# Two guest matrices one expert earlier in a weight ring, and conditioning sums at other places in a transformer block

## The diff under test

It does five things.

- `GUESTS`: each guest's item stands three places, that is one expert, earlier in the list (ahead of gate 24 and gate 28, in place of gate 25 and gate 29). TensorE uses it where it did.
- "ada_sum" 5 and its use come at unit 7, behind its projection, in place of unit 8; 6 comes before scores 0 in place of after them; 7 before the rotation of unit 10 and the scores; 8 behind the first half of the Fourier projection, before scores 8; 9 before the channel step of the Fourier part in place of after the out products. Additions stay where they are, but for their place among the steps of one unit.
- "tr" of unit u - 1 follows its rotation directly, before the scores and before the second half of the projection.
- "turn_out" 1 comes before `attend2(13)`.
- The waits of `fourier_seq_pe` and `turn_out2_pe` on `ada_used` become 10, and sum 9 loses two waits of its own that its old place needed.

```diff
--- before.py
+++ after.py
@@ -115,7 +115,7 @@
 CHUNKS1 = ["qb", "kb", "vb", "qa", "ka", "va"]
 
 
-GUESTS = {3 * e + 2: g for e, g in UNITS.items()}
+GUESTS = {3 * e - 1: g for e, g in UNITS.items()}
 
 
 def plan_items():
@@ -2009,7 +2009,7 @@
         def fourier_seq_pe():
 
             nc.tensor.wait_ge(fourier_steps, FA_C)
-            nc.tensor.wait_ge(ada_used, 9)
+            nc.tensor.wait_ge(ada_used, 10)
             for b in range(2):
                 n = 0
                 for t in range(T):
@@ -2181,7 +2181,7 @@
             pe = nc.tensor
             src, nh = out2_rows(g)
             pe.wait_ge(a2_o, g + 1)
-            pe.wait_ge(ada_used, 10 if g else 9)
+            pe.wait_ge(ada_used, 10)
             if g:
                 pe.wait_ge(on_act, 4 + g)
             for k in range(nh):
@@ -2232,9 +2232,13 @@
         def steps2():
             for u in range(8):
                 yield "proj", (u, (0, 1))
+                if u == 7:
+                    yield "ada_sum", 5
                 if 2 <= u < 4:
                     yield "turn_x", u - 2
                 yield "sum", u
+                if u == 7:
+                    yield "ada_use", 5
                 if u >= 2:
                     yield "ada_add", 1
                 if u == 3:
@@ -2245,47 +2249,40 @@
                     yield "ada_add", 1
                 if u >= 2:
                     yield "tr", u - 2
-            for u in range(8, 12):
-                s = 2 * (u - 9)
-                yield "proj", (u, (0,))
+            for u in range(8, 14):
+                wide = u < 12
+                s = 2 * (u - 9) if wide else u - 6
+                yield "proj", (u, (0,) if wide else (0, 1))
+                if u in (9, 11):
+                    yield "ada_sum", u // 2 + 2
+                    yield "ada_use", u // 2 + 2
                 if u == 8:
                     yield "tr", 6
                 yield "rope", u - 1
+                yield "tr", u - 1
                 if u > 8:
                     yield from attend2(s)
-                if u != 10:
-                    yield "ada_sum", (u + 3) // 2
-                yield "ada_add", 2
-                if u != 10:
-                    yield "ada_use", (u + 3) // 2
-                yield "proj", (u, (1,))
-                yield "tr", u - 1
+                yield "ada_add", 2 if wide else 1
+                if wide:
+                    yield "proj", (u, (1,))
                 yield "sum", u
-                yield "ada_add", 1
+                yield "ada_add", 1 if wide else 2
                 yield "gain", u
-                if u > 8:
+                if wide and u > 8:
                     yield from attend2(s + 1)
-                yield "ada_add", 2 if u == 8 else 1
-            for u in range(12, 14):
-                yield "proj", (u, (0, 1))
-                yield "rope", u - 1
-                *first, last = attend2(u - 6)
-                yield from first
-                yield "tr", u - 1
-                yield last
-                yield "ada_add", 1
-                yield "sum", u
-                yield "ada_add", 2
-                yield "gain", u
+                if wide:
+                    yield "ada_add", 2 if u == 8 else 1
             yield "fourier_proj", 0
+            yield "ada_sum", 8
+            yield "ada_use", 8
             yield from attend2(8)
-            yield "ada_sum", 8
             yield "ada_add", 3
-            yield "ada_use", 8
             yield "fourier_proj", 1
             yield from attend2(9)
             yield "ada_add", 3
             yield "fourier_first", 0
+            yield "ada_sum", 9
+            yield "ada_use", 9
             yield "fourier_chan", 0
             yield from attend2(10)
             yield "turn_out", 0
@@ -2295,10 +2292,8 @@
             yield "out_mm", (0, 0, 0)
             yield from attend2(12)
             yield "out_mm", (0, 0, 1)
-            yield "ada_sum", 9
-            yield "ada_use", 9
+            yield "turn_out", 1
             yield from attend2(13)
-            yield "turn_out", 1
             yield "out_mm", ("fourier", 0, 0)
             yield "out_mm", ("fourier", 0, 1)
             yield "out_mm", (0, 1, 0)
@@ -2327,10 +2322,8 @@
                         h2["tr_pe"](i, [(ada_used, summed)])
                         turned += 1
                 elif what == "ada_sum":
-                    pe.wait_ge(h2["put"], turned)
-                    if i == 9:
-                        pe.wait_ge(fourier_steps, FY_C)
-                        pe.wait_ge(on_act, 5)
+                    if turned:
+                        pe.wait_ge(h2["put"], turned)
                     ada_sum_pe(i, TR)
                     summed = i + 1
                 elif what == "fourier_proj":
```

## What the kernel has to compute

```
block 1:   attention (forgetting + dilated), then a mixture of 32 experts (each w_gate, w_up: 1024x512, w_down: 512x1024)
block 2:   params = silu(c) @ ada_w + ada_b          # six rows of 1024 per layer: shift, scale, gate, twice
           h  = rmsnorm(x) * (1 + scale) + shift
           q, k, v, f = split(h @ attn_w_in)         # 6 heads of differential attention, 4 Fourier groups
           kc, vc     = split(ctx_normed @ attn_w_in[k and v columns])
           x += gate * (concat(attention, fft2(f)) @ attn_w_out)
           then a mixture of 16 experts (each 1024x1024 gate, up, down; 32 tokens each)
block 3:   a gated short convolution in place of the attention, and again 16 experts
```

## Baseline

| | |
|---|---|
| time of three runs, median (lowest to highest) | 1999.55 us (1997.39 to 2000.08) |
| profiled execution: its time, its span | 1999.55 us, 1997.7 us |
| TensorE busy with matmuls | 1511.4 us (76%) |
| VectorE, ScalarE, GpSimd busy | 24%, 12%, 4% |
| moved by DMA | 717.34 MB, mean 359 GB/s |
| chain of waits, by what it consists of | DMA 52%, TensorE 34%, VectorE 5% |

### Profiler output for the unedited kernel

How to read it: one execution, slowest core, us unless ns; L and a number is a source line. 1 busy time by engine, 2 the same in 40 slices (tenths; PEclk the granted TensorE clock), 3 DMA queues, 4 the chain that set the end, 5 groups by cost and what they waited for, 6 DMA issues and landing times.

```text
span 1997.7 us, 28334 instructions
## 1 busy us (share of the span) xinstructions
PE 1511.4 (76%) x12460; PEld 844.2 (42%) x12460; DVE 481.9 (24%) x963; ACT 248.4 (12%) x605; POOL 83.0 (4%) x92
## 2 busy tenths in 40 slices
PE   7998797877688898897666667565997766667655
PEld 3455443444254353555423324223875433424322
DVE  3774321111112058843000000003543000000000
ACT  2222211111211122331000000001001000000000
POOL 1210000000000023100000000000000000000000
PEclk9998899888899999897878888877997877888778
DMA  9542699999999996466999999999984999999997
GB/s 363 199 181 84 230 404 421 423 421 422 422 416 417 414 334 254 165 251 249 418 425 420 419 424 421 419 422 401 347 327 165 424 420 419 423 420 420 422 420 320
DMA packets 122630, 717.34 MB, mean 359 GB/s; under 512 B 5904, under 2 KB 10512, under 8 KB 97808
## 3 DMA queue, kind: packets, MB, share of 16 engines
q1 hardware_dynamic: 121376, 713.24, 87.8%
q10 hardware_dynamic: 1136, 2.36, 0.3%
HBM read 714.54 MB, written 1.05 MB: 358 GB/s over the span
## 4 chain that ended last, share of the span: by engine, by line
DMA 52%; PE 34%; DVE 5%; issue 4%; POOL 2%; ACT 2%; SPq 0%; ACTq 0%; DVEq 0%; POOLq 0%
DMA ring<-in_moe_w_down 27%; DMA ring<-in_w_down 13%; DMA ring<-in_moe_w_up 10%; PE bank L1589 5%; PE bank L2449 4%; PE bank L481 4%; PE bank L1451 3%; PE bank L1541 3%; PE bank L1535 2%; PE bank L921 1%; PE bank L952 1%; PE bank L2211 1%; POOL small L273 1%; PE bank L1615 1%; DMA ring<-in_attn_w_in 1%
## 5 line engine op out<-in xcount | busy, mean ns | idle before, releaser
L1541 PE MATMUL bank<-ring,arena 128*32 128x256 f32 x3968 | 296.9, 454 | 152.2 <-DMA ring<-in_moe_w_up 94.0
L1589 PE MATMUL bank<-ring,arena 128*32 128x256 f32 x3008 | 250.4, 490 | 176.2 <-DMA ring<-in_moe_w_down 139.2
L1541 PEld LDWEIGHTS bank<-ring,arena 128*32 128x32 f32 x3968 | 146.4, 126 | 282.1 <-issue 111.4
L1589 PEld LDWEIGHTS bank<-ring,arena 128*32 128x32 f32 x3008 | 119.9, 135 | 294.3 <-issue 178.6
L1535 PE MATMUL bank<-ring,arena 128*32 128x512 f32 x1024 | 138.4, 662 | 44.7 <-DMA ring<-in_w_up 27.3
L481 PE MATMUL bank<-ring,hT 128*128 128x512 f32 (+1 forms) x352 | 154.7, 590 | 2.0 <-DVE hT L342 1.6
L1661 DVE TENSOR_TENSOR arena<-arena,bank 128x128 f32<-128x128 f32 (+1 forms) x64 | 22.7, 355 | 499.9 <-PE bank L1541 496.6
L1451 PE MATMUL bank<-arena,xn 128*128 128x128 f32 x512 | 126.6, 410 | 2.7 <-DVE arena L1483 2.7
L1451 PEld LDWEIGHTS bank<-arena,xn 128*128 128x128 f32 x512 | 123.6, 336 | 7.4 <-issue 4.3
L1615 PE MATMUL bank<-arena 32*128 32x256 f32 x1024 | 93.8, 436 | 16.3 <-PE bank L1615 10.6
L481 PEld LDWEIGHTS bank<-ring,hT 128*128 128x128 f32 x352 | 66.9, 197 | 71.8 <-issue 68.8
(11 more groups left out here) (283 smaller groups left out, 1303.7 us busy)
## 6 DMA issues: line engine op xcount, KB each, us to landing
ring<-in_moe_w_down SPq DMA_DIRECT2D x64, 2048.0 KB, 26.4
ring<-in_moe_w_gate SPq DMA_DIRECT2D x62, 2048.0 KB, 24.3
ring<-in_moe_w_up SPq DMA_DIRECT2D x62, 2048.0 KB, 26.7
ring<-in_w_gate SPq DMA_DIRECT2D x32, 2048.0 KB, 22.6
ring<-in_w_up SPq DMA_DIRECT2D x32, 2048.0 KB, 24.3
ring<-in_w_down SPq DMA_DIRECT2D x30, 2048.0 KB, 26.1
ring<-in_ada_w SPq DMA_DIRECT2D x24, 2048.0 KB, 13.2
ring<-in_attn_w_in SPq DMA_DIRECT2D x8, 2048.0 KB, 19.1
```

What stands on the lines that cost most here:

```text
L1541: last = nc.tensor.matmul(GU[up][32 * j:32 * j + 32, 0:QW], xgT[:, x + kk, a:a + C], w[:, kq, j * QW:(j + 1) * QW], start=(kk == 0), stop= ...
L1589: last = nc.tensor.matmul(z_bank(M)[32 * j:32 * j + 32, 0:QW], act_s[:, b, q * C:(q + 1) * C], w[:, kq, j * QW:(j + 1) * QW], start=(kk == ...
```

## Timing with the edit

The edit cost 1.7% of the run time.

| | before | after |
|---|---|---|
| median of four runs (lowest to highest) | 1998.47 us (1997.35 to 2000.08) | 2031.61 us (2028.95 to 2035.74) |
| ratio, 95% interval | | 1.0167 [1.0145, 1.019] |
| profiled execution: its time, its span | 1999.55, 1997.7 us | 2033.48, 2031.7 us |
| mean granted clock | 0.870 | 0.872 |

What follows compares the result with a forecast made beforehand. The prediction took the weight transfers of the DMA engines to bound the mixtures, and TensorE's stands to count in block 2. 1999.55 + 23.1 (guests) + 8.9 (block 2) gave 2031.6, rounded 2032 us, range 2014 to 2038.

Steps and rivals of the forecast that it cites:

- The queue runs dry behind two transfers: At each guest, two queued transfers cover 10.14 us of the 19.47 us until the units end; 11.6 us lost.
- part 1: Guest matrices loaded one expert earlier: the dry queue at both guests costs 23.1 us, bounds 20 to 26.
- 7.3 us for the landing of a transfer into an empty queue: Down 24, issued into the empty queue when the units end, lands 7.3 us later; the same at down 28.
- The engines are full again within a transfer: Behind each guest's gap the DMA engines are soon full again; nothing behind wins the loss back.
- The first guest starts later because it stands ahead of down 23, no loss: Down 23 lands one transfer later, at 584.4, but the guest's own transfer is no longer behind it: no loss.
- Unit 7 and 8, +0.5: Block 2: the 3.33 us wait for sum 5's use only changes its name, transposes now waiting for the rotation; 0.5 us lost.
- Units 10 to 12, +4.5: Block 2: sum 7 waits for the 24th addition, unit 11's transposes for the rotation; 3.8 and 0.7, together 4.5 us.
- Sum 9, +3.9 (5.3 - 1.4): Block 2, Fourier part: sum 9 waits for the last additions, scores 10 start 5.3 us later, 1.4 got back; net 3.9.
- Part 2 in all: Conditioning sums of block 2 at other places: 8.9 us slower in all, between 4.9 faster and 12 slower.
- B: Rival: the queue runs dry at the guests, but block 2 gains 4.9 us; 2018 us, chance 0.20.
- C: Rival: the queue doesn't run dry or the loss is caught up, and block 2 loses; 2008 us, chance 0.08.
- D: Rival: faster, DMA engines never stop and sums leave TensorE's waits; 1993.4 us, turning point four transfers, chance 0.06.

Runs made afterwards that it cites:

- the steps from one to three places: Kernel before with only the guests moved one, two or three places earlier in the list: ratios 1.0031, 1.0058 and 1.0123.
- the guests alone: Kernel before with only the guests' items moved one expert earlier, block 2 as before: 2026.46 us, ratio 1.0123.
- block 2 alone: Kernel before with only block 2 reordered, the guests at their old place: 2006.63 us, ratio 1.0034.
- sum 7 alone: Kernel before with only sum 7 and its use moved before the rotation of unit 10 and scores 4: ratio 1.0008, +1.6 us.
- the transposes alone: Kernel before with only the transposes of unit u - 1 moved directly behind its rotation, all sums at old places: ratio 1.0036, +7.2 us.
- The kernel with four: Kernel before with the guests one place earlier, behind up 24 and up 28, so four transfers cover the wait: ratio 1.0031, 6.2 us slower.
- the kernel with all sums moved: Kernel before with all five sums of block 2 moved, transposes and guests at their old places: ratio 1.0012, +2.3 us.
- the control with half the unit matmuls: Kernel before, guests at their old place, with the second half of each guest unit's matmuls left out: 2002.1 us, ratio 1.0011.
- with three transfers behind: Kernel before with the guests two places earlier, behind gate 24 and gate 28, block 2 as before: ratio 1.0058, 11.6 us slower.

## Review

### Why the prediction was right, and where its steps missed

The forecast was 2032 us, measured were 2031.61. That closeness is in part luck: the forecast added 32.0 us to a base of 1999.55, the kernel became 33.1 us slower than 1998.47, and within the 32.0 several steps missed in opposite directions. Both mechanisms, the dry queue and TensorE's stands in block 2, are the ones forecast. Point by point:

- **The queue runs dry behind two transfers.** Right, shown by SyncE's queue, by the two empty stretches and by the steps from one to three places.
- **The size of part 1.** 23.1 us, measured 24.6 (21 to 28). Three terms were off, not all in one direction, in the kernel with both parts. The prediction took the slower of two cases of the earlier trace rows for the start of the units, 19.47 us from landing to their end; in the profile of after both guests had the fast one, 590.73 + 14.00 - 586.73 = 18.0 (its lower bound said 18.04). In the profile of the guests alone it was the slow one, 19.65. So the case differs between executions, with the granted clock at the down product. The prediction took the first case because a wait of 2.99 us stands before it; the wait alone doesn't decide, as the last section shows.
- **7.3 us for the landing of a transfer into an empty queue.** Too small: down 24 and down 28 landed 8.0 and 7.9 us after their issue. Behind each of them five more are issued within 4.6 us, where the transfer of the earlier trace rows, issued at 893.22, had the next one 4.07 us behind it; whether that is the cause stays open. So for each guest it was 18.0 + 8.1 - 15.2 = 10.9 us. For a transfer that GpSimd issues, the Trainium skill (DMA: Bandwidth & Descriptors, Anatomy of one DMA) gives about 2.0 us fixed beside the bytes at 436 GB/s, 6.8 us for 2 MB as an estimate from that page; these transfers are SyncE's, and the trace is 1.2 us above that.
- **"The engines are full again within a transfer", nothing lost behind the gap.** Missed: the next three transfers took 16.0 and 15.9 us in place of 15.2, 1.5 us for both guests. The forecast waits of 7 us of TensorE for the down matrix behind the gaps were 3.43 and 3.37.
- **The first guest starts later because it stands ahead of down 23, no loss.** Right: down 23 is computed 7.4 us later, 5.1 of them the guest ahead of it and 2.1 from before. From there to down 31 one transfer fewer is left, so this is no loss.
- **Unit 7 and 8, +0.5.** Too high. Scores 0 start at +0.7 after and at -2.1 with block 2 alone, but sum 6 now stands ahead of them; the half projection behind both, where the two orders meet again, starts at -0.3 and -3.1. The working hid two larger terms: sum 5's move gains 3.4 to 4.8 us by itself, and the transposes' move takes most of it. The step said "the wait has only changed its name"; that two edits with opposite signs stood behind the name was not priced. Nor were the moves of sums 6 and 8, which the prediction puts at nothing without a reason; no timing here prices them.
- **Units 10 to 12, +4.5.** Measured: scores 4 at +5.3, scores 6 at +6.4, the Fourier projection at +4.1, and from the half projection just named to the Fourier projection +4.4, with block 2 alone +4.7. The size was right; the split was not. 3.8 was put down to sum 7 with the use, rotation and transposes of unit 10 behind it, and 0.7 to the transposes of unit 11. The single moves show the reverse: sum 7 alone reaches the Fourier projection with +0.5, the transposes alone with +5.3, of which 1.8 are there at scores 0 already.
- **Sum 9, +3.9 (5.3 - 1.4).** Scores 10 come 8.3 - 4.1 = 4.2 later, 1.9 is given back, 2.3 remains; timed alone 2.8. The mechanism is the one forecast (the stand of 6.07 ahead of L411), its size was put too high: from the channel step to scores 10 it took 885.89 - 883.15 = 2.74 us where 3.29 had been carried over from the earlier trace rows, sum 9 began some 0.3 earlier than assumed, and 0.5 more is given back.
- **Part 2 in all.** 8.9 predicted, 6.8 (4 to 9) measured with this part alone. Its excess of 2.1 and the shortfall of 1.5 in part 1 nearly cancel, so the total is closer than its terms; that is luck. Most of the excess is sum 9's.
- **The rivals.** B (block 2 gains) and C (the queue holds) are ruled out by the two parts alone. D put its turning point at four transfers behind down 23. The kernel with four is still 6.2 us slower than before, so the point lies above four. In the order of before six stand behind down 23, the guest among them, and the share stays full. The Trainium skill's advice to issue a transfer early and wait for it late (same page, Rules for kernel authors), which the prediction named for D, is not borne out by this ring: each place earlier made the kernel slower.

Open remain why the kernel with all sums moved is some 2 us slower than the single timings of sums 5, 7 and 9 add up to (the intervals overlap, and sums 6 and 8 were not timed alone), and why the control with half the unit matmuls was 2.2 us slower.

### What to carry to other kernels

In a ring of slots that is filled in strict order, count what stands behind the item that waits for the longest-held slot: their transfer times must cover the hold, the work ahead of it and a whole exposed landing, here more than four of 5.07 us. An early issue is only free as long as this holds. When a block is reordered, price each moved statement alone, by what stands behind it on its engine: a gain (sum 5) and a loss (the transposes) can hide in one unchanged total, and the kernel with the gain alone, 0.2% faster than before in two timings, is the better one.

### What the hardware showed unexpectedly

- **A queue holds less than its transfers at a landing.** When down 23 had landed, gate 25 and up 25 were outstanding, 4.19 MB. The engines then moved some 3.3 us at 434 GB/s and 5 us at 272, 1.4 + 1.4 = 2.8 MB, before the share fell to 0.01: a third of the two was already there, and by 595 us, 8.3 us after the landing, the queue was empty, where two whole transfers would have taken 10.1. The loss isn't changed by it, since it is counted from landing to landing. The Trainium skill (DMA: Bandwidth & Descriptors, Queues, rings and completion order) says that each DMA engine takes its own descriptors in ring order, and that a transfer is spread over up to 16 of them, with no order of completion between transfers. The 2.8 MB left fit that.
- **A transfer of 2048 KB into an empty queue lands 7.3 us after its issue with the next 4.07 us behind it, and 7.6 to 9.0 us behind a gap, with four or five more issued soon after it.** These are 8.0 and 7.9 us in the kernel with both parts and with three transfers behind, 7.8 twice with the guests alone, 9.0 and 7.6 with four behind. In a full queue one lands every 5.07.
- **The same 32 matmuls of the down product took 1.93 us at a granted clock of 1.00, and 3.58 to 3.64 at 0.50 to 0.53.** The two levels are 2.4 and 1.2 GHz. The length of the wait just ahead does not tell which one comes: in the kernel before, the product behind a wait of 2.96 us ran at the upper level. Its row and stretch, and then the stretches at 586.73 and 612.87 of after (the granted clock is the third figure from the end):

```profile
549.37 1.93 PE L1589 MATMUL bank<-ring,arena 128*32 128x256 f32 x32 [2.96 <-DMA ring<-in_w_down]
549.37:551.30 1.93, 1.93 (x40) 1.41 (x40) 0.00 (x0) 0.00 (x0) 0.00 (x0) 1.00 1.00 424
...
586.73:588.66 1.93, 1.93 (x40) 1.41 (x40) 0.00 (x0) 0.00 (x0) 0.00 (x0) 1.00 1.04 441
612.87:616.51 3.64, 3.64 (x38) 1.99 (x40) 0.00 (x0) 0.00 (x0) 0.00 (x0) 0.50 1.01 432
```

In a DMA-bound stage a slow product is hidden, but ahead of a guest it pushes back the release of a slot by about 1.5 us, and so made most of the difference between 10.9 us and 12.4 and 12.1 us per guest. In block 2, where nothing hides it, it adds to the price of a stand, as behind the 3.33 us of the earlier trace rows.
